# A gMLP layer with a conv-gated FFN on 8 cores: the first x tile scaled on another engine, halo rows copied at an earlier step, output tiles in groups of three

**Trace summary.** One profiled execution on the slowest core, in us unless ns is written; L12 is line 12 of the kernel. 1 busy time (PEld: TensorE's weight loads), 2 busy tenths in 40 slices (PEclk: granted clock), 3 DMA queues, 4 the chain that ended last, 5 costly groups with the idle time before them and its releaser, 6 DMA issues.

```text
span 375.8 us, 6329 instructions; the slowest of 8 cores (373.9 to 375.8 us)
## 1 busy us (share of the span) xinstructions
PE 364.1 (97%) x2484; PEld 337.6 (90%) x2484; DVE 266.5 (71%) x409; ACT 216.2 (58%) x350; POOL 41.3 (11%) x68
## 2 busy tenths in 40 slices
PE   3999999999999999999999999999999999999994
PEld 3888888898999999999999999999999998888883
DVE  3584369588677786665699999998888888345421
ACT  5752695888355436535476668666566655434313
POOL 1002103200133250101231000000000000000001
PEclk9999999999999999999999999999999999999998
DMA  7999333355546424655463457765555655554302
GB/s 193 306 325 275 116 114 112 112 169 134 203 150 237 144 89 156 227 179 184 166 207 120 167 177 216 222 189 190 187 169 179 207 175 170 177 213 160 122 2 112
DMA packets 19326, 65.29 MB, mean 174 GB/s; under 512 B 2272, under 2 KB 3424, under 8 KB 19168
## 3 DMA queue, kind: packets, MB, share of 16 engines
q1 hardware_dynamic: 19152, 64.87, 53.0%
q10 hardware_dynamic: 144, 0.01, 0.0%
HBM read 63.82 MB, written 1.05 MB: 173 GB/s over the span
## 4 chain that ended last, share of the span: by engine, by line
PE 83%; issue 8%; POOL 3%; DVE 2%; DMA 1%; ACT 1%; POOLq 0%; SPq 0%; ACTq 0%
PE ps L788 79%; PE ps L889 3%; POOL mixed L770 2%; DMA w_raw<-weights 1%; POOL mixed L768 1%; DVE w_lo L465 1%; PE ps L988 0%; DVE operand_a L535 0%; DVE mixed L511 0%; PE ps L812 0%; ACT w_hi L313 0%; PE ps L851 0%; PE ps L849 0%; PE ps L818 0%; DVE scratch L730 0%
## 5 line engine op out<-in xcount | busy, mean ns | idle before, releaser
L465 DVE TENSOR_TENSOR w_lo<-w_raw,w_hi 128x1024 fp32r<-128x1024 f32 x112 | 138.7, 1241 | 71.4 <-ACT w_hi L313 71.0
L313 ACT ACTIVATE w_hi<-w_raw 128x1024 fp32r<-128x1024 f32 x112 | 118.0, 1055 | 97.2 <-PE ps L788 94.9
L788 PE MATMUL ps<-operand_a,w_hi 128*128 128x258 f32 x768 | 138.6, 282 | 0.3 <-DVE operand_a L535 0.3
L788 PEld LDWEIGHTS ps<-operand_a,w_hi 128*128 128x128 f32 x768 | 119.0, 189 | 0.5 <-DVE operand_a L535 0.5
L788 PE MATMUL ps<-operand_a,w_lo 128*128 128x258 f32 x384 | 108.8, 283 | 0.0
L788 PE MATMUL ps<-operand_b,w_hi 128*128 128x258 f32 x448 | 82.3, 285 | 0.0
L788 PEld LDWEIGHTS ps<-operand_a,w_lo 128*128 128x128 f32 x384 | 72.5, 189 | 0.0
L788 PEld LDWEIGHTS ps<-operand_b,w_hi 128*128 128x128 f32 x448 | 69.4, 189 | 0.3
L788 PE MATMUL ps<-operand_b,w_lo 128*128 128x258 f32 x224 | 63.3, 282 | 0.0
L788 PE MATMUL ps<-w_hi,operand_c 128*128 128x512 f32 x176 | 55.6, 395 | 0.0
L788 PE MATMUL ps<-w_hi,operand_a 128*128 128x512 f32 x168 | 53.2, 395 | 0.0
(11 more groups left out here) (99 smaller groups left out, 302.0 us busy)
## 6 DMA issues: line engine op xcount, KB each, us to landing
w_raw<-weights SPq DMA_DIRECT2D x112, 512.0 KB, 3.4
x<-x_t SPq DMA_DIRECT2D x8, 192.0 KB, 8.3
w_raw<-weights SPq DMA_DIRECT2D x4, 256.0 KB, 5.6
row<-v_bias SPq DMA_DIRECT2D x1, 1024.0 KB, 8.3
out<-scratch SPq DMA_DIRECT2D x4, 256.0 KB, 2.2
b_s<-gate_bias SPq DMA_DIRECT2D x1, 516.0 KB, 13.3
row<-out_gain SPq DMA_DIRECT2D x1, 512.0 KB, 7.0
ws<-gate_w SPq DMA_DIRECT2D x1, 256.0 KB, 9.9
```

Source lines behind the costliest of these rows:

```text
L313: nc.scalar.activation(w_hi[:, p % SPLIT, :], w_raw[:, p % RAW, :], ACT.Copy).then_inc(w_hi_ready, 1)
L465: nc.vector.tensor_tensor(w_lo[:, p % SPLIT, :], w_raw[:, p % RAW, :], w_hi[:, p % SPLIT, :].bitcast(f32), ALU.subtract).then_inc(w_ready, 1)
L788: mm = nc.tensor.matmul(out_ap, left[l], right[r], start=first and n == 0, stop=last and n == 2)
```

**Timings so far.**

| what | value |
|---|---|
| time, median of 3 runs | 377.49 us (377.3 to 400.32) |
| time of the profiled execution | 377.61 us |
| span of its slowest core | 375.8 us |
| TensorE matmul busy | 364.1 us (97%) |
| VectorE busy | 266.5 us (71%) |
| ScalarE busy | 216.2 us (58%) |
| GpSimd busy | 41.3 us (11%) |
| HBM traffic | 173 GB/s over the span |

**Reference program.**

```python
h = rms_norm(x, g1)
z = gelu(h @ w_in + b_in)                 # 1024 -> 4096
u, v = split(z)                           # 2048 each
v = rms_norm(v, g_v)
v = tril(w_s) applied over chunks of 128 tokens, 4 groups of 512 features, + b_s
x = x + (u * v) @ w_out                   # 2048 -> 1024
h = rms_norm(x, g2)
z = causal_conv3(h @ w_up) + conv_b       # 1024 -> 5632
g, v = split(z)
x = x + (silu(g) * v) @ w_down            # 2816 -> 1024
return rms_norm(x, g_final)
```

**Change tried.** The transfer of the first half panel is issued before that of the first x tile. VectorE scales that x tile (with its own semaphore, first_x_ready), while ScalarE begins with the rounding of the half panel; the x tiles from the second on stay with ScalarE, and its count of them is one lower. VectorE copies its halo rows one panel earlier in its program. On TensorE the first mix stands before the transposes of the halo rows. The output tiles go in groups of three, three and two, for each group first the first half of the sum, then the second; the panels are laid out in that order on the host, and the first six panels of the projection, not four, carry waits for the gated tiles.

```diff
--- before.py
+++ after.py
@@ -53,7 +53,8 @@
     PANELS = D0 + 2 * DQ
     assert PANELS == weights.shape[0]
 
-    OUT_ORDER = [(2 * pair + i, half) for pair in range(KT // 2) for half in range(2) for i in range(2)]
+    OUT_GROUPS = ((0, 1, 2), (3, 4, 5), (6, 7))
+    OUT_ORDER = [(m, half) for group in OUT_GROUPS for half in range(2) for m in group]
     RAW, SPLIT = 4, 4
     HALVED = 2
     SUM_AFTER = 5
@@ -183,6 +184,7 @@
         g_out_loaded = sem("g_out_loaded")
         w_loaded = [sem(f"w_loaded{s}") for s in range(RAW)]
         y_stored = sem("y_stored")
+        first_x_ready = sem("first_x_ready")
         first_hi_ready = sem("first_hi_ready")
         first_ready = sem("first_ready")
         first_loaded = [sem(f"first_loaded{p}") for p in range(HALVED)]
@@ -274,11 +276,13 @@
 
 
             for p in range(PANELS):
-                if p < KT:
+                if 0 < p < KT:
                     load_x(p)
                 if p < HALVED:
                     halves = weights[p].rearrange("q n -> (q n)").rearrange("(h q n) -> h q n", h=2, q=P)
                     sp.dma_start(w_raw[:, p, 0:COLS], halves[0]).then_inc(first_loaded[p], 16)
+                    if p == 0:
+                        load_x(p)
                     sp.dma_start(w_raw[:, p, COLS:PANEL], halves[1]).then_inc(w_loaded[p], 16)
                     continue
                 if p >= RAW:
@@ -339,6 +343,8 @@
                 nc.scalar.activation(xg[:, 0, k, :], x[:, k, :], ACT.Copy, scale=g_mix[:, k:k + 1]).then_inc(xg_hi_ready, 1)
 
             def square_x(k):
+                if k == 0:
+                    act.wait_ge(x_loaded[0], 16)
                 nc.scalar.activation(x_sq[:, k, :], x[:, k, :], ACT.Square).then_inc(x_squared, 1)
 
             act.dma_start(par[:, 0:2 * KT], scales).then_inc(gains_loaded, 16)
@@ -349,7 +355,8 @@
 
             act.wait_ge(gains_loaded, 16)
             for k in range(SPLIT):
-                x_hi(k)
+                if k:
+                    x_hi(k)
                 if k < HALVED:
                     act.wait_ge(first_loaded[k], 16)
                     nc.scalar.activation(w_hi[:, k, 0:COLS], w_raw[:, k, 0:COLS], ACT.Copy).then_inc(first_hi_ready, 1)
@@ -572,7 +579,10 @@
                                         ALU.add).then_inc(x_summed, 1)
 
             def x_lo(k):
-                dve.wait_ge(xg_hi_ready, k + 1)
+                if k:
+                    dve.wait_ge(xg_hi_ready, k)
+                else:
+                    dve.wait_ge(first_x_ready, 1)
                 nc.vector.scalar_tensor_tensor(out=xg[:, 1, k, :], in0=x[:, k, :], scalar=g_mix[:, k:k + 1],
                                                in1=xg[:, 0, k, :].bitcast(f32), op0=ALU.mult,
                                                op1=ALU.subtract).then_inc(xg_ready, 1)
@@ -580,6 +590,8 @@
             nc.vector.memset(ones[:, :], 1.0).then_inc(constants, 1)
             nc.vector.memset(minus_half[:, :], -0.5).then_inc(constants, 1)
             dve.wait_ge(gains_loaded, 16)
+            dve.wait_ge(x_loaded[0], 16)
+            nc.vector.tensor_scalar(xg[:, 0, 0, :], x[:, 0, :], g_mix[:, 0:1], None, ALU.mult).then_inc(first_x_ready, 1)
             for k in range(SPLIT):
                 x_lo(k)
                 if k < HALVED:
@@ -659,7 +671,7 @@
                             in1=ws_part(c, 0).bitcast(f32), op0=ALU.mult, op1=ALU.subtract).then_inc(ws_ready, 1)
                     dve.wait_ge(b_s_loaded, 16)
                     dve.wait_ge(par_loaded, 16)
-                if p == U0 + MIX_LAG:
+                if p == U0 + MIX_LAG - 1:
                     dve.wait_ge(rows_cleared, 1)
                     for g in range(1, GROUPS, 2):
                         dve.wait_ge(halo_summed, g + 1)
@@ -878,7 +890,10 @@
 
                 x_parts = [parts(xg, k, slice(c * P, (c + 1) * P)) for c in range(CH)]
                 w_parts = weight_cols(k, f)
-                pe.wait_ge(xg_hi_ready, k + 1)
+                if k:
+                    pe.wait_ge(xg_hi_ready, k)
+                else:
+                    pe.wait_ge(first_x_ready, 1)
                 pe.wait_ge((first_hi_ready, w_hi_ready)[f], k + 1)
                 for n, (l, r) in enumerate(((0, 0), (1, 0), (0, 1))):
                     if n == 1:
@@ -926,10 +941,10 @@
                              (lambda k: pe.wait_ge(h_ready, k + 1)) if i == 0 else None)
                 if i == MIX_LAG - 1:
                     halo_sums()
+                if i >= MIX_LAG:
+                    mix(i - MIX_LAG)
                 if i == MIX_LAG:
                     halo_turn()
-                if i >= MIX_LAG:
-                    mix(i - MIX_LAG)
             for i in range(AT - MIX_LAG, AT - LATE_MIX):
                 mix(i)
 
@@ -942,7 +957,7 @@
                     else:
                         pe.wait_ge(mix_drained, AT)
                 features_out(O0 + n, O_BANKS[m], gated, half * KT, half == 0, half == 1,
-                             (lambda k: pe.wait_ge(gated_ready, k + 1)) if n < 4 else None)
+                             (lambda k: pe.wait_ge(gated_ready, k + 1)) if n < 6 else None)
                 if n == 0:
                     for i in range(AT - LATE_MIX, AT):
                         mix(i)
@@ -1035,7 +1050,7 @@
 
     w_in, w_out = a["a_w_in"][0], a["a_w_out"][0]
     halves = np.stack([row_tiles(w_out[:aw // 2], P), row_tiles(w_out[aw // 2:], P)])
-    out_panels = halves.reshape(2, kt // 2, 2, P, PANEL).transpose(1, 0, 2, 3, 4).reshape(-1, P, PANEL)
+    out_panels = np.stack([halves[half, m] for group in ((0, 1, 2), (3, 4, 5), (6, 7)) for half in range(2) for m in group])
     up_panels = (a["ffn_w_up"][0].reshape(kt, P, 2, ft, P).transpose(3, 2, 1, 0, 4).reshape(2 * ft, P, PANEL))
     weights = np.ascontiguousarray(np.concatenate([
         w_in[:, aw:aw + 1024].reshape(kt, P, 1024), paired(w_in[:, aw + 1024:]), row_tiles(w_in[:, :aw], P), out_panels, up_panels, paired(a["ffn_w_down"][0])]))
```

**Predicted.** The prediction took TensorE, 97% busy, to bound the kernel. An earlier start (0.3 us), no halo-row wait (0.4) and no gated-tile wait (0.3) sum to 1.0 us, giving 376.5 us, range 375.7 to 377.5.

**Effect.** Change in run time: -0.48%.

The median fell from 377.64 to 375.99 us (six runs each). The ratio is 0.9952 with a 95% interval of 0.9939 to 0.9965, which is 1.8 us off 377.64 (1.3 to 2.3): a gain clear of noise, and well within 2%. The 375.99 us lie near the lower end of the forecast range (375.7 to 377.5), with nearly twice the forecast gain of 1.0 us.

What follows compares the result with a forecast made beforehand.

Steps and rivals of the forecast that it cites:

- these three stops: TensorE's late start, its wait for VectorE's halo rows and its wait for a gated tile: 0.3 + 0.4 + 0.3 = 1.0 us.
- TensorE's idle time is all that counts: Whole kernel: work on another engine counts only if it starts TensorE earlier or ends one of its few waits.
- three separate waits go: On TensorE: start 0.3 us sooner, halo-row wait of 0.4 and gated-tile wait of 0.3 removed, adding to 1.0 us.
- The size of the two waits: TensorE's waits for VectorE's halo rows and for a gated tile's low part: 0.4 and 0.3 us, both to go.
- the earlier copy and the mix in front of the transposes remove the halo wait: At the halo rows: VectorE's earlier copy and mix(0) before the transposes together remove TensorE's 0.4 us wait.
- The start: First matmul: both operands ready between 5.1 and 5.5 us, 0.1 to 0.5 us sooner; 0.3 taken.
- VectorE's scaling of the x tile: At the start: scaling the first x tile on VectorE costs at most about ScalarE's 0.6 us.
- the x tile, which the prediction had landing between 4.5 and 4.9 us: At the start, transferred second: lands at 4.5 with its own 3.3 us, 4.9 if the bytes take the same time together.
- The half panel: At the start: with the transfer order swapped, the first half panel of weights lands at about 4.5 us.
- The strongest way to the other side: x lands late, VectorE's scaling and subtractions queue, TensorE starts later and a later split is delayed: about 378.5 us.

**Why the prediction was right, and its terms too small.**

**The main cause.** The kernel went from 377.64 to 375.99 us because TensorE, 97% busy, lost three stops: in the profiles of the two kernels it begins 0.70 us sooner, it no longer waits for VectorE's halo rows (0.68 us off the stretch from the first halo sum to the fifth mix of gate tiles), and it no longer waits for the last gated tile (0.50 us off the stretch from the last mix to the second sums of squares). Each part by itself shortened the cores' mean span: the new start alone by 0.45 us, the earlier copy with the first mix ahead of the transposes by 1.1, the groups of three alone by 0.67.

The prediction said that these three stops go and added them up to 1.0 us. The stops and the direction were right; all three terms were too small, and the measured time stayed within the range because that was wide enough for it.

**That TensorE's idle time is all that counts** was right. Busy times of the other engines stayed within 1 us, and no more than 0.07 us of the gain was given back, in the first stage: from the second sums of squares to the last matmul, 188 us took the same to 0.01 us.

**That three separate waits go** was right. With only the earlier copy and the mix ahead of the transposes, the tile's wait stayed on all eight cores; with only the groups of three, the halo wait stayed; with only the new start, both stayed.

**The size of the two waits** is one place where the sum failed. The prediction took 0.4 and 0.3 us from the profile's list of TensorE's waits. Their two stretches became 0.68 and 0.50 us shorter. Matmuls of 258 columns start every 0.12 us and each is shown as 0.28 long, so the list begins to count 0.16 us late: the halo gap was 0.63 us from start to start, 0.35 of it listed and 0.51 of it lost. At the gated tile the interval after the wait was slow as well (0.22 instead of 0.12), and 0.51 us were lost for 0.25 listed. The Trainium skill has the mechanism of the overlap in "TensorE: Matmul & The Clock Gate", section "Step-by-step: what each phase is for": the drain of one matmul overlaps the fill of the next. The measured spacing of 0.12 us fits that; the 0.28 is a modelled length, so no run here shows the drain itself.

The halo wait is also not one number. It was 0.3 to 0.4 us on all cores of the profile before, and 0.9 on five of eight cores when only the start was changed. VectorE's copies began 3.6 to 3.8 us after the first halo sum on the cores with the short wait and 4.25 after it on those five; what puts VectorE half a microsecond behind on some cores stays open.

**That the earlier copy and the mix in front of the transposes remove the halo wait** credited two edits where one does it. With the copy moved and the transposes left where they were, no wait was left and the stretch took 18.66 to 18.69 us, against 18.57 to 18.67 with both and 19.2 to 19.8 with neither. The mix in front may add a little: with both, five of eight cores took 18.57 and also 0.13 us less in the next stretch, which no core did with the copy alone. The copy alone shortened the cores' mean span by 0.6 us, on a chip where most cores had the short wait.

**The start** was put at 0.3 us sooner and came 0.70 sooner in the pair of profiles. With nothing else changed the first matmul came at 5.21 us, 0.37 sooner than the 5.58 of the profile before; timed so, the gain was 0.9 us (0.4 to 1.4), and by the cores' mean span 0.45. Two terms of it were too large. VectorE's scaling of the x tile, taken as at most 0.6 us like ScalarE's, took 0.42. And the x tile, which the prediction had landing between 4.5 and 4.9 us, landed at 4.29 on average (4.01 to 4.75 over the cores); with only the start changed it landed at 4.59 (4.08 to 5.09), which is most of the difference between the two starts, so part of the 0.70 came by chance. The half panel was there sooner than the 4.5 us that were taken, too (3.71 on average), but on seven of eight cores TensorE waited for x. VectorE's operation with a second tensor, on the same 128 x 384, takes 0.62. The Trainium skill says in "VectorE: DVE Perf Modes", section "Mode 2×_2P — use both read ports for one tensor", that fp32 tensor_scalar can use both read ports for its one tensor; the 0.42 beside 0.62 agrees in direction, at this size by a factor of 1.5. The full gain needs both the order of the transfers and the second engine. With x transferred first again and VectorE still scaling it, the mean start was 5.91 us, 0.88 behind the landing of the half panel on every core; in the kernel before it was 0.80 behind it on six of eight, without the second engine. With the new order but both operations on ScalarE the mean start was 5.31; with both, 4.88 and 5.21 in two profiles.

**The strongest way to the other side**, VectorE's queue falling behind at either place, did not come. In the kernel after, VectorE's next panel split ended at 92.27 us, behind the copies, and TensorE's list shows no wait but that at the start.

What stays open: the 0.13 us between the fifth and the last mix. That stretch takes 28.41 or 28.28 us; the shorter time came only where the mix stands ahead of the transposes, and not on all cores there. It is no single gap: between two cores of one run that differ so, the lead grows in small steps over the panels behind the transposes.

**What to carry to other kernels.**

A wait of TensorE in such a list is measured from the modelled end of the last matmul (0.35 us listed here for 0.51 lost); measure the gap from start to start, less the usual spacing, and add the interval behind it. When an in-order engine holds up a busy one, look first at what stands ahead of the late instruction in its own program: here, moving one copy past one split was worth the whole wait. When two operands gate the first matmul, try the first transfer for the one with the longer work behind it (0.63 us against 0.42 here; it was the larger transfer as well, and the two were not told apart), and put the works on two engines.

**What the runs showed of the hardware.**

The first matmuls run at half the later rate. Of 128x512 they start every 0.43 us at first, and then every 0.23 us; the last of the longer intervals begins 2.7 to 5.7 us after the first matmul (64 core traces). The kernel after, its slowest core, TensorE by stretch (us, busy and count, granted clock, DMA share, GB/s):

```profile
4.00:8.00 4.00, 2.92 (x7) 1.00 0.85 194
14.00:18.00 4.00, 4.00 (x19) 1.00 1.00 318
```

The view prints a granted clock of 1.00 for both stretches, but for the first it has no record to go by: on this core the trace's records of the clock begin at 11.21 us, with 1.00, after TensorE had been multiplying since 5.08, and the spacing changes at 11.20. On 63 of the 64 core traces the first record lies within 0.2 us of the change. So a lower clock in the first stretch, at the lower of the two levels (1.2 and 2.4 GHz), fits the doubled spacing, though no record shows it.

The length of the slow part shows no dependence on when TensorE starts (correlation -0.08), so a sooner start is kept; but it scatters by more than the start's gain, and one profile cannot show a gain of that size at the end of the first stage.

A VectorE copy of 4 partitions by 512 out of PSUM took 0.68 us, as long as a subtraction over 128 x 512 (0.69).
